# Mixture-of-experts encoder step: result rows stored per expert, final normalisation interleaved by token tile

## What was changed

In the loop over pairs GpSimd stores each expert's 64 rows as soon as VectorE has copied them: two DMAs of 512 KB in place of one of 1024 KB. At the end each gather has a semaphore of its own, so VectorE can use the first row of a tile before the second has come. Mean, square root and scaling are done for each tile and interleaved with the combinations; one extra square root on a spare word stands ahead of the squares on ScalarE. SP issues the result's stores, a tile at a time as it is scaled, and waits for them.

```diff
--- before.py
+++ after.py
@@ -424,10 +424,11 @@
         cn_ready = sem("cn_ready")
         vec_ready = sem("vec_ready")
         xr_loaded = sem("xr_loaded")
-        y_loaded = [sem(f"y_loaded{i}") for i in range(3)]
+        y_loaded = [[sem(f"y_loaded{i}_{c}") for c in range(2)] for i in range(3)]
         fin_out = sem("fin_out")
         zeroed = sem("zeroed")
         out_stored = sem("out_stored")
+        rows_out = sem("rows_out")
         xn2_stored = sem("xn2_stored")
         perm_written = sem("perm_written")
         rest_zeroed = sem("rest_zeroed")
@@ -558,6 +559,12 @@
 
             for b in range(4):
                 wait_apart(sp, rounds_ready, slot_full[b], n * (NPAIR * 3 * 16) + (LOADS_MOE[b] + (1 if b == 0 else 0)) * 16)
+
+            for i, (r, p0, n) in enumerate([(0, NM, P - NM), (P - NM, 0, P), (2 * P - NM, 0, PL)]):
+                sp.wait_ge(fin_out, i + 1)
+                sp.dma_start(O["y_p"][0, r:r + n, :], xtok[p0:p0 + n, i, :]).then_inc(rows_out, 16)
+            sp.dma_start(O["y_s"][0], xtok[PL:NL, 2, :]).then_inc(rows_out, 16)
+            sp.wait_ge(rows_out, 16 * 4)
 
 
         @block.tensor
@@ -1158,11 +1165,12 @@
                     split_weights(p, 6 * e + 6)
 
 
+            act.activation(small[:, 9:10], small[:, 9:10], ACT.Sqrt)
             for i, (t, n) in enumerate(TT):
                 act.wait_ge(fin_ss, i + 1)
                 act.activation(y1[0:n, i, :], xtok[0:n, i, :], ACT.Square, accum_out=small[0:n, 18 + i:19 + i]).then_inc(fin_sq, 1)
-            act.wait_ge(fin_var, 1)
-            act.activation(small[:, 21:24], small[:, 21:24], ACT.Sqrt).then_inc(fin_std, 1)
+                act.wait_ge(fin_var, i + 1)
+                act.activation(small[:, 21 + i:22 + i], small[:, 21 + i:22 + i], ACT.Sqrt).then_inc(fin_std, 1)
 
 
         @block.vector
@@ -1661,18 +1669,40 @@
                     last.then_inc(y_out, 1)
 
 
-            for i, (t, n) in enumerate(TT):
-                v.wait_ge(y_loaded[i], 16 * 2)
-                step(v.scalar_tensor_tensor(out=xtok[0:n, i, :], in0=y1[0:n, i, :], scalar=w1[0:n, i, :],
-                                            in1=xtok[0:n, i, :], op0=ALU.mult, op1=ALU.add))
-                v.scalar_tensor_tensor(out=xtok[0:n, i, :], in0=y2[0:n, i, :], scalar=w2[0:n, i, :],
-                                       in1=xtok[0:n, i, :], op0=ALU.mult, op1=ALU.add).then_inc(fin_ss, 1)
-            v.wait_ge(fin_sq, 3)
-            root_mean(18, 21, DM, fin_var, fin_std)
-            step(v.reciprocal(small[:, 0:3], small[:, 21:24]))
-            for i, (t, n) in enumerate(TT):
+            def take(i, c):
+
+                t, n = TT[i]
+                v.wait_ge(y_loaded[i][c], 16)
+                if c == 0:
+                    step(v.scalar_tensor_tensor(out=xtok[0:n, i, :], in0=y1[0:n, i, :], scalar=w1[0:n, i, :],
+                                                in1=xtok[0:n, i, :], op0=ALU.mult, op1=ALU.add))
+                else:
+                    v.scalar_tensor_tensor(out=xtok[0:n, i, :], in0=y2[0:n, i, :], scalar=w2[0:n, i, :],
+                                           in1=xtok[0:n, i, :], op0=ALU.mult, op1=ALU.add).then_inc(fin_ss, 1)
+
+            def mean(i):
+                v.wait_ge(fin_sq, i + 1)
+                v.tensor_scalar(small[:, 21 + i:22 + i], small[:, 18 + i:19 + i], 1.0 / DM, EPS, ALU.mult, ALU.add).then_inc(fin_var, 1)
+
+            def scaled(i):
+                t, n = TT[i]
+                v.wait_ge(fin_std, i + 1)
+                step(v.reciprocal(small[:, i:i + 1], small[:, 21 + i:22 + i]))
                 v.scalar_tensor_tensor(out=xtok[0:n, i, :], in0=xtok[0:n, i, :], scalar=small[0:n, i:i + 1],
                                        in1=nbf[0:n], op0=ALU.mult, op1=ALU.mult).then_inc(fin_out, 1)
+
+            take(0, 0)
+            take(0, 1)
+            take(1, 0)
+            mean(0)
+            take(1, 1)
+            scaled(0)
+            take(2, 0)
+            mean(1)
+            take(2, 1)
+            scaled(1)
+            mean(2)
+            scaled(2)
 
 
         @block.gpsimd
@@ -1771,11 +1801,12 @@
                 pool.wait_ge(rows_gathered, (p + 1) * 16)
                 pool.wait_ge(rows_t_done, p + 1)
                 gather(p + 1, p + 2)
-                pool.wait_ge(y_out, p * 2 + 3)
-                pool.dma_start(slot_out[bass.ds(p * P, P), :].rearrange("(e s) n -> s e n", e=2), ysb[0:CAP]).then_inc(y_stored, 16)
-                pool.wait_ge(y_stored, (p + 1) * 16)
+                for e in range(2):
+                    pool.wait_ge(y_out, p * 2 + (e + 2))
+                    pool.dma_start(slot_out[bass.ds(p * P + e * CAP, CAP), :], ysb[0:CAP, e, :]).then_inc(y_stored, 16)
+                pool.wait_ge(y_stored, p * 32 + 32)
                 pool.sem_inc(y_free, 1)
-            wait_apart(pool, rounds_ready, y_stored, nr * (NPAIR * 16))
+            wait_apart(pool, rounds_ready, y_stored, nr * (NPAIR * 32))
             wait_apart(pool, rounds_ready, rows_gathered, nr * (NPAIR * 16) + 16)
             wait_apart(pool, rounds_ready, xgt_ready, nr * NPAIR + 1)
             wait_apart(pool, rounds_ready, groups_done, nr * (NPAIR * 12) + G_MOE)
@@ -1784,18 +1815,14 @@
                 for i, (t, n) in enumerate(TT):
                     for c, dst in enumerate((y1, y2)):
                         pool.indirect_dma_start(out=dst[0:n, i, :], out_offset=None, in_=table,
-                                                in_offset=bass.IndirectOffsetOnAxis(ap=slot_i[0:n, c, i:i + 1], axis=0)).then_inc(y_loaded[i], 16)
+                                                in_offset=bass.IndirectOffsetOnAxis(ap=slot_i[0:n, c, i:i + 1], axis=0)).then_inc(y_loaded[i][c], 16)
             with pool.If(nr > 1):
                 results(slot_out[:, :])
             with pool.Else():
                 results(slot_out[0:ROUND_ROWS, :])
 
-            pool.wait_ge(fin_out, 3)
-            for i, (r, p0, n) in enumerate([(0, NM, P - NM), (P - NM, 0, P), (2 * P - NM, 0, PL)]):
-                pool.dma_start(O["y_p"][0, r:r + n, :], xtok[p0:p0 + n, i, :]).then_inc(out_stored, 16)
-            pool.dma_start(O["y_s"][0], xtok[PL:NL, 2, :]).then_inc(out_stored, 16)
             pool.wait_ge(cn_stored, 32 * NH)
-            pool.wait_ge(out_stored, 16 * 12)
+            pool.wait_ge(out_stored, 16 * 8)
 
 
 # ---- launch: one core; inputs and outputs as the reference has them ----
```

## The program it belongs to

```python
def hier_moe(x, w_rg, b_rg, w_re, b_re, w_g, w_u, w_d):
    ...
    gates = jnp.sum(jax.nn.one_hot(eid, N_EXPERTS, dtype=F32) * top_w[..., None], axis=1)
    out = jnp.zeros((B * L, D), F32)
    for e in range(N_EXPERTS):
        hdn = jax.nn.silu(xf @ w_g[e]) * (xf @ w_u[e])
        out = out + gates[:, e:e + 1] * (hdn @ w_d[e]).astype(F32)
    return out.astype(x.dtype).reshape(B, L, D)

def rmsnorm(x, w):
    xf = x.astype(F32)
    xf = xf * lax.rsqrt(jnp.mean(xf * xf, axis=-1, keepdims=True) + EPS)
    return (xf * w.astype(F32)).astype(x.dtype)

    x = x + hier_moe(rmsnorm(x, p['norm2_w']), ...)
    y_prompt = rmsnorm(xp, norm_f_w)[:, N_META:]
    y_sample = rmsnorm(xs, norm_f_w)
```

## The kernel as it stood

| what | value |
|---|---|
| time, median of 3 runs | 2123.28 us |
| the profiled execution | 2126.67 us, its span 2125.2 us |
| mean granted TensorE clock | 0.938 |
| busy share PE / DVE / ACT / POOL | 89% / 59% / 47% / 5% |
| chain that ended last | PE 76%, DVE 9%, DMA 8%, issue 4%, ACT 2%, POOL 1% |
| last four slices of 40 (53.1 us each), PE in tenths | 8, 8, 6, 0 |
| last four slices, DVE in tenths | 8, 7, 6, 3 |
| last four slices, DMA in tenths | 9, 8, 5, 4 |

### One profiled run, no edit

How to read it: one execution, slowest core, us unless ns; L and a number is a source line. 1 busy time by engine, 2 the same in 40 slices (tenths; PEclk the granted TensorE clock), 3 DMA queues, 4 the chain that set the end, 5 groups by cost and what they waited for, 6 DMA issues and landing times.

```text
span 2125.2 us, 27688 instructions
## 1 busy us (share of the span) xinstructions
PE 1898.9 (89%) x11579; PEld 1679.6 (79%) x11579; DVE 1248.4 (59%) x1347; ACT 1001.4 (47%) x928; POOL 100.0 (5%) x188
## 2 busy tenths in 40 slices
PE   6999999999999999999999999656888888888860
PEld 5999999999999999999999999644555555556540
DVE  4764553466555556634344544435888888888763
ACT  4334554453344444442333323205767767676741
POOL 3001001000000000000000000010000000000001
PEclk8999999999999999999999999857999989999885
DMA  7655464454444444455566585415899889889854
GB/s 170 159 159 134 128 162 132 117 149 122 127 127 127 127 127 130 129 159 161 155 157 193 155 203 158 189 37 217 346 385 364 350 332 399 347 336 405 326 200 138
DMA packets 379016, 426.94 MB, mean 201 GB/s; under 512 B 13727, under 2 KB 358651, under 8 KB 362265
## 3 DMA queue, kind: packets, MB, share of 16 engines
q1 hardware_dynamic: 369497, 384.24, 55.6%
q0 software_dynamic: 8080, 34.21, 4.7%
q10 hardware_dynamic: 1344, 7.09, 1.2%
HBM read 410.06 MB, written 15.45 MB: 200 GB/s over the span
## 4 chain that ended last, share of the span: by engine, by line
PE 76%; DVE 9%; DMA 8%; issue 4%; ACT 2%; POOL 1%; DVEq 0%; ACTq 0%; POOLq 0%; SPq 0%
PE bank L583 15%; PE bank L585 15%; PE bank L584 15%; DMA ring<-in_w_exp_down 4%; PE bank L878 3%; PE bank L879 3%; DVE w_low L1620 3%; PE bank L880 3%; PE bank L639 3%; PE bank L743 2%; PE bank L745 2%; PE bank L744 2%; PE bank L847 1%; PE bank L848 1%; PE bank L861 1%
## 5 line engine op out<-in xcount | busy, mean ns | idle before, releaser
L1211 DVE TENSOR_TENSOR low<-ring,high 128x2048 fp32r<-128x2048 f32 x172 | 394.1, 2291 | 564.8 <-ACT high L911 564.5
L583 PE MATMUL bank<-x_high,high 128*128 128x304 f32 x2160 | 661.4, 306 | 1.1 <-DVE low L1211 1.1
L585 PE MATMUL bank<-x_high,low 128*128 128x304 f32 x2160 | 652.2, 302 | 0.0
L911 ACT ACTIVATE high<-ring 128x2048 fp32r<-128x2048 f32 x172 | 329.1, 1913 | 543.7 <-DMA ring<-in_w_in 320.9
L584 PE MATMUL bank<-x_low,high 128*128 128x304 f32 x1904 | 572.3, 301 | 0.0
L1620 DVE TENSOR_TENSOR w_low<-ring,w_high 128x2048 fp32r<-128x2048 f32 x194 | 433.5, 2282 | 68.8 <-ACT w_high L1125 67.6
L1125 ACT ACTIVATE w_high<-ring 128x2048 fp32r<-128x2048 f32 x194 | 364.1, 1913 | 144.1 <-PE bank L880 75.9
L583 PEld LDWEIGHTS bank<-x_high,high 128*128 128x128 f32 x2160 | 406.1, 188 | 6.2 <-issue 3.3
L585 PEld LDWEIGHTS bank<-x_high,low 128*128 128x128 f32 x2160 | 406.1, 188 | 0.0
L584 PEld LDWEIGHTS bank<-x_low,high 128*128 128x128 f32 x1904 | 358.6, 188 | 1.4
L847 PE MATMUL bank<-w_high,xs 128*128 128x512 f32 x512 | 212.3, 415 | 27.5 <-DVE w_low L1620 17.6
(11 more groups left out here) (357 smaller groups left out, 2103.5 us busy)
## 6 DMA issues: line engine op xcount, KB each, us to landing
ring<-in_w_in SPq DMA_DIRECT2D x120, 1024.0 KB, 5.6
ring<-in_w_exp_gate SPq DMA_DIRECT2D x33, 2048.0 KB, 10.4
ring<-in_w_exp_up SPq DMA_DIRECT2D x32, 2048.0 KB, 7.4
ring<-in_w_exp_down SPq DMA_DIRECT2D x32, 2048.0 KB, 9.5
ring<-in_w_proj_rnn SPq DMA_DIRECT2D x20, 1024.0 KB, 5.9
ring<-in_w_proj_mlstm SPq DMA_DIRECT2D x16, 1024.0 KB, 5.9
ring<-in_w_out SPq DMA_DIRECT2D x16, 1024.0 KB, 5.9
slot_out<-HB POOLq DMA_DIRECT2D x8, 1024.0 KB, 11.8
```

Source lines behind the costliest of these rows:

```text
L583: pe.matmul(dst, hi[:, k, :], rhs_high(k), start=(k == 0), stop=False)
L585: last = pe.matmul(dst, lo[:, k, :], rhs_high(k), start=False, stop=(k == KD - 1))
L911: act.activation(high[n % 4], raw[n % 4], ACT.Copy).then_inc(t_split, 1)
L1211: v.tensor_tensor(low[n % 4], raw[n % 4], high[n % 4].bitcast(F32), ALU.subtract).then_inc(t_rest, 1)
```

## A guess before measuring

The prediction took the serial chain behind the last matmul as what bounds the span: 12.2 us saved there plus 1 us in the loop, 2123.3 - 13.2 = 2110 us, between 2104 and 2116.

## Measured

Change in run time: -1.2%.

The kernel after takes 2098.10 us (median of 4 runs, 2097.67 to 2100.89) against 2123.63 us (median of 4) beside it: the ratio is 0.9875, 95% interval [0.9854, 0.9897], a gain of 25.5 us. A second series gave 2101.85 us against 2125.14, 0.9892 [0.9877, 0.9907], 23.3 us by the medians; the kernel after thus differs by some 4 us between the two series. The forecast was 2110 us, between 2104 and 2116. The profiled execution took 2100.89 us, its span is 2099.4 us (before: 2125.2).

What follows compares the result with a forecast made beforehand.

Steps and rivals of the forecast that it cites:

- the landing: Result stores at the kernel's end: last data out at 2105.5 us on SP's queue, against about 2117.7 before.
- The store to the table of the last pair: Behind the last matmul: 512 KB remain of 1024 KB (6.76 us), 1.5 us off, so the gathers start 1.5 us earlier.
- Combination and scaling: VectorE's work behind the gathers ends near 2101.2 us against 2107.3: 6.1 us saved, the store's 1.5 us among them.
- The loop: Loop over pairs: same bytes, half of each pair's 1024 KB store moves to mid-pair; 1 us gained over all pairs.
- its rival: Mid-pair stores delay weight loads some 3 us a pair, 24 us over 8 pairs: 2135 us; slower given 0.05.

## Looking back

### Why the prediction was wrong

**The main cause of the measured gain is the end of the program: 13.6 of the 25.8 us between the two profiled spans lie between the last scaling and the end of the span, 17.85 us before and 4.3 after. The prediction had 6.1 us there.** It has two parts, and the prediction saw one: 7.0 us are the stretch behind the last landing, which was 7.5 us while GpSimd waited for the last store and is 0.5 us with SP waiting, and 6.6 us are the earlier landing.

- *The part it missed, and the step that failed: 7 us behind the last byte.* The prediction reckoned only up to the moment at which the last store has landed (2117.7 us before) and so carried what follows, up to the end of the span at 2125.2, over unchanged, at nothing saved. It depends on which engine waits for the last store. With GpSimd waiting the span ended 7.5 us behind the last landing (kernel before), 8.1 us (kernel after, with its stores issued by GpSimd), 8.1 us (kernel before with its store to the table cut in two), and 7.9 us (kernel after with nothing added but a wait of GpSimd for SP's stores). With SP alone waiting it was 0.5 us (kernel after) and 0.4 us (kernel before, with the stores moved to SP and nothing else changed). The kernel with the added wait decides it: same stores, same queue, same landing of 3.4 us, and from the last scaling to the end 11.7 us in place of 4.3. What GpSimd does in that time the trace doesn't show: no instruction counted as busy, no DMA traffic. That stays open.
- *The part it saw: the landing.* The prediction gave 4.3 us from the last scaling to the landing of the last store, against 10.3 before; measured were 3.8. But it put this down to SP's queue beside the early start of the large stores, and nearly all of it comes from the latter. With the stores moved to SP and still issued in one burst, the last 256 KB took 7.6 us (8.4 before). With the stores left to GpSimd and issued tile by tile they took 3.5 us, against 3.4 on SP's queue; the other three stores landed 0.1 to 0.3 us sooner on SP's. The Trainium skill, page "DMA: Bandwidth & Descriptors", section "Specifications", puts the first byte of a DMA at about 1 us from GpSimd and about 0.6 us from SP, which makes 0.4 us, an estimate by that page. No row here times the first byte; the whole landings differ by 0.1 to 0.3 us, in the same direction and by less, and the measurement decides.

The other terms of the sum:

- *The store to the table of the last pair.* The prediction took 1.5 us off for half of the bytes. The store took 4.12 us in place of 6.76, and with what follows it the first gather came 6.7 us behind the last copy in place of 9.5: 2.9 us. The term was too small by 1.4 us. The Trainium skill, page "DMA: Bandwidth & Descriptors", section "Anatomy of one DMA — SWDGE (gpsimd) path", fits a fixed 2.0 us and the bytes at 436 GB/s; for 512 KB less that makes 1.2 us, an estimate by that page, where 2.6 us were measured on this store of 64 partitions, and the measurement decides.
- *Combination and scaling.* Right in mechanism and nearly in size: the second rows of tile 1 bound the start of the long VectorE run (they came 15.8 us behind the first gather before and 15.9 after), and from there to the last scaling it took 14.9 us in place of 20.0. The stretch from first gather to last scaling is 35.8, 35.1 and 35.6 us in the three profiled executions with the old order and 30.7, 29.8, 29.3, 31.1 and 30.7 in the five with the new one. The prediction had 4.6 us in all beside the earlier start of the gathers; measured were 5.1.
- *The loop.* The prediction took 1 us over all pairs, and its rival feared that the stores in mid-pair would delay weight loads there by 3 us a pair. Both happened in part. Loads of the down weights beside the pair's 1024 KB took 11.4 to 12.6 us in the chain of waits and 10.2 to 11.1 beside 512 KB, and the first half of a pair (up to its first expert's copy) went from about 37.1 to 35.8 us. In the second half the load of up weights at mid-pair, 7.3 to 7.6 us in the kernel before, took 9.8 to 11.0 us in four of the eight pairs of the kernel after, 8.3 in one and 7.7 to 7.8 in three, and the half went from 38.6 to 39.3 us in the mean over all traces. So the rival's delay came, at 1 to 2 us in some pairs and not 3 us in each. Over seven first halves and eight second ones that is 9.1 less 5.6 us by rounded means, about 3.5 us gained. Cutting the store in two and changing nothing else gained 4.0 to 8.5 us, of which 2.9 are the last store's. So the loop gained, by 1.1 to 5.6 us; but with the single store put back into the kernel after, the profiled loop did not get longer (566.3 against 566.4 us), so the size is not settled. Why the first half wins more than the second loses, and why only some pairs lose, was not tried.

The terms add up: the prediction's 13.2 us, plus 7.5 for the end (7.0 for the silent stretch, 0.5 for the landing), 3.2 for the loop and what lies ahead of it, 1.4 for the store and 0.5 for the combination, are the 25.8 us between the two profiled spans.

### What to carry to other kernels

Measure the end of the program by which engine waits last, not only by when the last byte lands: in this kernel a final wait on GpSimd cost 7.5 to 8.1 us behind the landing, and the same wait on SP 0.4 to 0.5 us. Issue large result stores as soon as their tile is ready, so that only small ones stand behind the last operation; moving the queue alone shortened the last landing here by 0.8 of 8.4 us. In a loop whose DMA engines are busy most of the time (86% here), try cutting a large store so that no one stretch carries all of it, but look at both halves of the turn before counting the gain, which was 1.1 to 5.6 us of 570 here.

### What the runs showed of the hardware

- A wait at the end of GpSimd's program, for a semaphore that SP's stores raise, lengthens the end of the span by 7.4 us (11.7 against 4.3 behind the last scaling) with no instruction counted as busy and no transfer in the trace.
- The landing of a 256 KB store goes by what was issued just ahead more than by the queue: 8.4 us (GpSimd) and 7.6 us (SP) behind 2 MB issued in one burst, 3.5 us and 3.4 us where the large ones had gone earlier.
